# Mixer weights cast on the way in by GpSimd's DMAs, and the first norm's weight multiplied into h

## The chip, the cores and the metric

The kernel runs on all 8 cores of one Trainium2 chip. There is one launch, and the cores exchange nothing. The metric is the device time of the slowest core, in microseconds (us). In the rows PE is TensorE, PEld its weight loads, DVE is VectorE, ACT is ScalarE, POOL is GpSimd and SP is SyncE, which only issues DMAs here.

## What is computed

One layer on x of 4 sequences of 8192 tokens and 1024 features. Cut to what matters:

```
h    = rmsnorm(x, norm_pre_mix)
proj = h @ w_in                                   # 1024 x 4360
aq, ak, av, mq, mk, mv, mo, mi, mf, gates = split(proj)
attn  = sliding_window_attention(rope(aq), rope(ak), av, sinks)        # window 128
mq, mk = silu(causal_depthwise_conv([mq, mk], conv_w, conv_b))
cell  = head_rmsnorm(mlstm_chunkwise(mq, mk, mv, mi, mf), mlstm_head_norm)   # chunks of 128
mlstm = sigmoid(mo) * cell
merged = sigmoid(gates_a) * (attn @ w_attn_branch) + sigmoid(gates_m) * (mlstm @ w_mlstm_branch)
x = x + rmsnorm(merged @ w_out, norm_post_mix)
h2 = rmsnorm(x, norm_pre_ffn);  y = (silu(h2 @ w_gate) * (h2 @ w_up)) @ w_ffn_out
x = x + rmsnorm(y, norm_post_ffn)
```

where rmsnorm(x, g) is x times the reciprocal root of its mean square, times g. All inputs are float32; the matrix products run on bfloat16 operands.

## The kernel before

Each core has half a sequence, 4096 tokens. It needs the state that the recurrent cell has at its start, so it first runs the 4096 tokens ahead of its own through the part that makes this state: the **prefix**, steps s = -2 to 15 of 256 tokens each, from about 17 to 285 us. Then come the core's own tokens through the whole mixer, steps s = 16 to 33 (the **main** steps, about 55 us each when full), and last the feed-forward part, from about 1190 us to the end.

Every engine has a program of its own, written by hand (`pe_mix`, `act_mix`, `dve_mix`, `pool_mix`, `sp_mix`), and works it off in that order; semaphores tie them together. So an instruction that waits holds all that stands behind it on its engine.

A group g is 128 tokens. For each, SP loads xb (`load_x`, three buffers, so a load waits until `h_done` says that a buffer is read), ScalarE sums the squares (`square_x`, line 825), GpSimd makes the reciprocal root (`rstd_x`, lines 1478 and 1479), VectorE multiplies (`head`, line 1082: x times a number per token, into bfloat16 h) and TensorE transposes h (`turn_h`, line 346). A prefix step projects the gates and mk (line 333), VectorE runs the convolution (`conv`, lines 1172 and 1174: 4 instructions), the running maximum (`running_max`, lines 1136 to 1147) and the state (line 1195); `to_spread` writes the small matrix Rm (lines 1152 to 1155), and TensorE's `spread` (line 399) opens the next turn of this loop. GpSimd weighs the values (`weigh_v`, line 1493).

The mixer's weights are float32 in memory and are wanted as bfloat16 in the tile `arena`. SP loads them in pieces of at most 1024 columns by 128 rows into four staging buffers (mergedT, prb and the two xr, which the main steps use later). The first 8 pieces (gates, mk, mv) are cast on VectorE by `load_first`, which stands behind `head(0)` and `head(1)` and ahead of all other work of VectorE. The other 48 are cast on GpSimd by `cast`, two in a prefix step and eight in step 16 (the last eight, all of w_out). The cast of a w_in piece also multiplies by norm_pre_mix (one number per row of w_in, `gpre`); that of w_mlstm_branch by the head norm's weight, that of w_attn_branch by 0.5. A piece's load waits until its buffer has been cast four pieces ago, and TensorE's `weights(key)` waits for a count of casts.

In main steps `cell_floor` (VectorE, lines 1262 and 1263), `cell_scale` (GpSimd, lines 1546 and 1552, output T2g) and `cell_out` (VectorE, line 1273, output mo_out) follow one another; `conv` for the next step stands behind `cell_out` on VectorE. GpSimd also issues 33 DMAs that cast the feed-forward weights from memory to memory (`convert`, line 1539).

Of the kernel before, what the change touches and what calls it, by code (L numbers as in the profile page):

```python
# [46 lines left out]
def build_program():  # L47
# [13 lines left out]
    gains_d = din("gains", [128, 3, D])  # L61
    gpre_d = din("gpre", [128, 8])
# [18 lines left out]
    with ExitStack() as es:  # L81
# [16 lines left out]
        NSTG = 4  # L98
        stg_in = [sem("stg_in%d" % i) for i in range(NSTG)]
        w_cd = sem("w_cast_dve")  # L100
        w_cp = sem("w_cast_pool")
# [71 lines left out]
        with ExitStack() as e1:  # L173
# [18 lines left out]
            qT = carve(4, 2 * T1)  # L192
# [6 lines left out]
            gpre = sb("gpre_s", [128, 8], F32)  # L199
# [18 lines left out]
            junkn = sb("junkn", [128, 4, 128], BF16)  # L218
# [27 lines left out]
            mo_out = sb("mo_out", [128, 512], BF16)  # L246
# [5 lines left out]
            attn_o = sb("attn_o", [128, 512], BF16)  # L252
# [6 lines left out]
            consts = [(gpre, gpre_d), (hng, hng_d), (sinks, sinks_d), (bif, bif_d), (convw, convw_d), (convb, convb_d), (flag, flag_d),  # L259
# [4 lines left out]
            w_end = {}  # L264
            first = []
            for (a, b) in [(C_MI, C_MQ), (C_MK, C_MV), (C_MV, C_MO)]:
                g = max(1, min(4, 1024 // (b - a)))
                for k0 in range(0, 8, g):
                    first.append((Wi[:, :, a:b], w_in_v[:, k0:k0 + g, W_COL[a]:W_COL[a] + b - a], k0, g, b - a))
                w_end[a] = (w_cd, len(first))  # L270
            later = []
            for (a, b) in [(C_AQ, C_AK), (C_AK, C_MI), (C_MQ, C_MK), (C_MO, C_GA), (C_GA, C_GA + 512), (C_GM, C_GM + 512),
                           (C_GA + 512, C_GM), (C_GM + 512, INW)]:
                g = max(1, min(4, 1024 // (b - a)))
                for k0 in range(0, 8, g):
                    later.append((Wi[:, :, a:b], w_in_v[:, k0:k0 + g, W_COL[a]:W_COL[a] + b - a], k0, g, b - a, "in"))
                w_end[a] = (w_cp, len(later))
            for (name, dst, src, nk) in (("ab", Wab, w_ab, 4), ("mb", Wmb, w_mb, 4), ("o", Wo, w_o, 8)):
                sv = src.rearrange("(kc p) n -> p kc n", p=128)
                for kc in range(nk):  # L280
                    later.append((dst[:], sv[:, kc:kc + 1, :], kc, 1, D, name))
                w_end[name] = (w_cp, len(later))
            NF, NL = len(first), len(later)

            load_at = {}
            left = NL
            for s in range(-2, NP):
                k = min(left - 8, 2)
                load_at[s] = (NL - left, NL - left + k)
                left -= k  # L290
            load_at[NP] = (NL - left, NL)

            def stage(i, g, w):
                return stg[i % NSTG][:, 0:g * w].rearrange("p (a b) -> p a b", a=g)

# [3 lines left out]
            def qtok(g):  # L299
                return slice((g % 4) * 128, (g % 4) * 128 + 128)  # L300
# [4 lines left out]
            def pe_mix(e):  # L305
# [18 lines left out]
                def weights(key):  # L324
                    s, v = w_end[key]
                    if v > seen.get(s.name, 0):
                        seen[s.name] = v
                        e.wait_ge(s, v)
# [182 lines left out]
                def branches(t, ob):  # L511
                    if ob == 0:
                        weights("mb")
                        gone(("aoT", 2 * t + 1))
                        gone(("moT", 2 * t + 1))
# [161 lines left out]
            def sp_mix(e):  # L677
# [13 lines left out]
                def load_first(i):  # L691
                    dst, src, k0, g, w = first[i]
                    if i >= NSTG:
                        e.wait_ge(w_cd, i - NSTG + 1)
                    e.dma_start(out=stage(i, g, w), in_=src).then_inc(stg_in[i % NSTG], 16)

                def load_later(j):
                    dst, src, k0, g, w, name = later[j]
                    i = NF + j
                    if j >= NSTG:  # L700
                        e.wait_ge(w_cp, j - NSTG + 1)
                    else:
                        e.wait_ge(w_cd, NF - NSTG + j + 1)
                    e.dma_start(out=stage(i, g, w), in_=src).then_inc(stg_in[i % NSTG], 16)

# [11 lines left out]
                def load_xr(g):  # L717
                    m = g - 2 * NP
                    if m >= 2:
                        e.wait_ge(x_out[m % 2], 16 * (m // 2))  # L720
                    else:
                        e.wait_ge(w_cp, NL)
# [8 lines left out]
                load_first(0)  # L731
# [11 lines left out]
                load_cs(NP)  # L743
                e.dma_start(out=gpost[:], in_=gains_d[:, 0, :]).then_inc(gp_in, 16)
                for j in range(NSTG):
                    load_later(j)
                for s in range(-2, NP):
                    j0, j1 = load_at[s]
                    if 2 * s + 9 <= 2 * NP + 1:
                        load_x(2 * s + 9)  # L750
                    if j0 < j1:
                        load_later(j0 + NSTG)
# [688 lines left out]
            def pool_mix(e):  # L1441
# [149 lines left out]
                for s in range(-2, NP):  # L1591
# [12 lines left out]
                    if j0 < j1:  # L1604
                        cast(j0)
# [466 lines left out]
```

## Time and profile before

| | |
|---|---|
| median of 3 runs | 2124.48 us (2124.27 to 2125.91) |
| the profiled execution | 2126.77 us; span of its slowest core (7) 2125.2 us |
| spans of the eight cores | 2118.9 to 2125.2 us |
| busy share of the span | PE 93%, DVE 47%, POOL 42%, ACT 39% |
| mean granted TensorE clock, core 7 | 0.969 of full |

The profile page holds the profiled execution on the slowest core. Times in the rows count from the start of its span. The granted clock in a row is a share of 2.4 GHz, so that 0.5 is the lower of the two levels, 1.2 GHz. A chain of waits is followed back from the last instruction: each piece is what released the next.

### The profile page before, as it was taken

What the parts mean: (1) busy time and instruction counts of PE and PEld (TensorE: products, weight loads), DVE (VectorE), ACT (ScalarE), POOL (GpSimd) and SP (SyncE); (2) the same over time, 40 slices, a digit from 0 to 9 for tenths busy, and PEclk for the clock granted to TensorE, in tenths of its full rate; (3) what the DMA queues carried; (4) which work ended last, traced back from release to release, by engine and by line L of the source; (5) the groups of instructions that cost most, each with busy time, mean ns of one, the idle gap of its engine ahead of it and who ended that gap; (6) DMA issues with size and microseconds to landing.
All of it is one profiled execution on the core that took longest, in us unless ns stands there. A gap on an engine that the chain in (4) does not pass through costs nothing.

```text
span 2125.2 us, 44446 instructions; the slowest of 8 cores (2118.9 to 2125.2 us)
## 1 busy us (share of the span) xinstructions
PE 1975.7 (93%) x13505; PEld 1141.3 (54%) x13505; DVE 1005.7 (47%) x2552; ACT 838.2 (39%) x1906; POOL 888.7 (42%) x1278
## 2 busy tenths in 40 slices
PE   2787858999999999999999999999999999999998
PEld 1444535666666666666666544444444444444443
DVE  3777766776777767767774221212121222222121
ACT  3677644555555555555554221213122222212111
POOL 2777776666666666666555202020211102020202
PEclk7788878999999999999999999999999999999999
DMA  7545342444444443431221682011121202030201
GB/s 207 152 157 156 114 133 53 81 88 89 84 90 76 91 93 93 93 93 41 73 61 51 207 250 99 21 68 52 50 70 35 85 15 97 9 109 11 80 1 60
DMA packets 102149, 185.23 MB, mean 87 GB/s; under 512 B 8864, under 2 KB 59424, under 8 KB 101792
## 3 DMA queue, kind: packets, MB, share of 16 engines
q1 hardware_dynamic: 76048, 165.09, 24.6%
q0 software_dynamic: 25872, 17.30, 6.6%
q8 instruction: 118, 1.93, 0.4%
q14 instruction: 111, 0.91, 0.1%
HBM read 166.11 MB, written 50.86 MB: 102 GB/s over the span
## 4 chain that ended last, share of the span: by engine, by line
PE 79%; DVE 8%; issue 5%; POOL 3%; ACT 2%; DMA 1%; DVEq 1%; SPq 1%; POOLq 0%; ACTq 0%
PE PS L333 29%; PE PS L1854 29%; PE PS L1897 14%; DVE cacc L1174 2%; PE PS L346 1%; POOL nsc L1546 1%; PE PS L469 1%; DVE cacc L1172 1%; ACT hT L833 1%; PE PS L491 1%; POOL T2g L1552 1%; DMA mergedT<-w_in 1%; PE PS L500 1%; DVE Cst L1195 1%; ACT junkn L915 1%
## 5 line engine op out<-in xcount | busy, mean ns | idle before, releaser
L333 PE MATMUL PS<-hT,arena 128*128 128x256 bf16 (+1 forms) x2816 | 343.2, 276 | 0.6 <-DVE arena L1070 0.5
L1961 DVE TENSOR_TENSOR f_actT<-f_sg,PS 128x512 bf16<-128x512 bf16 x176 | 120.8, 687 | 441.0 <-PE PS L1854 395.7
L333 PE MATMUL PS<-arena,hT 128*128 128x512 bf16 (+2 forms) x1536 | 311.8, 348 | 6.9 <-ACT hT L833 4.4
L1854 PE MATMUL PS<-hT,arena 128*128 128x512 bf16 x1408 | 307.2, 377 | 0.0
L1854 PE MATMUL PS<-f_h2T,arena 128*128 128x512 bf16 x1408 | 306.5, 379 | 0.0
L1897 PE MATMUL PS<-arena,f_actT 128*128 128x512 bf16 x1408 | 305.2, 379 | 0.0
L333 PEld LDWEIGHTS PS<-hT,arena 128*128 128x128 bf16 x2816 | 272.0, 99 | 55.5 <-issue 14.1
L1925 ACT ACTIVATE f_sg<-PS 128x512 bf16<-128x512 f32 x176 | 104.2, 596 | 347.8 <-PE PS L1854 346.8
L1897 PEld LDWEIGHTS PS<-arena,f_actT 128*128 128x128 bf16 x1408 | 137.8, 98 | 166.1
L1854 PEld LDWEIGHTS PS<-f_h2T,arena 128*128 128x128 bf16 x1408 | 137.3, 98 | 163.3
L1854 PEld LDWEIGHTS PS<-hT,arena 128*128 128x128 bf16 x1408 | 134.2, 96 | 165.2
L333 PEld LDWEIGHTS PS<-arena,hT 128*128 128x128 bf16 x1536 | 138.4, 104 | 131.1 <-issue 38.1
L1972 DVE SCALAR_TENSOR_TENSOR f_r<-PS,f_yst,f_gains 128x512 f32<-128x512 f32 x64 | 45.1, 747 | 283.3 <-POOL f_yst L1829 283.3
L1821 POOL TENSOR_SCALAR f_hst<-f_hst 128x1 f32<-128x1 f32 x28 | 5.3, 190 | 384.7 <-ACT f_h L1908 384.7
L1827 POOL TENSOR_TENSOR f_yst<-f_yst 128x1 f32<-128x1 f32 x32 | 6.2, 193 | 359.2 <-ACT f_h L1940 359.2
L1174 DVE SCALAR_TENSOR_TENSOR cacc<-PS,convw_s,cacc 128x256 f32<-128x256 f32 x288 | 139.3, 484 | 31.1 <-DVE cacc L1174 0.5
L1940 ACT ACTIVATE f_h<-PS 128x512 bf16<-128x512 f32 x64 | 38.2, 597 | 275.3 <-PE PS L1897 275.3
L866 ACT ACTIVATE arena<-PS 128x512 bf16<-128x512 f32 x128 | 76.4, 597 | 176.6 <-PE PS L333 175.7
L333 PE MATMUL PS<-arena 128*128 128x256 bf16 x1024 | 132.9, 273 | 0.0
L1562 POOL TENSOR_TENSOR mergedT<-prb 128x256 bf16<-128x256 f32 x128 | 93.9, 738 | 74.1 <-DVE prb L1284 73.9
L333 PE MATMUL PS<-arena,mergedT 128*128 128x512 bf16 x512 | 115.6, 379 | 3.1 <-POOL mergedT L1562 3.1
L1284 DVE SCALAR_TENSOR_TENSOR prb<-arena,PS 128x512 f32<-128x512 bf16 x128 | 87.3, 684 | 59.3 <-PE PS L333 53.6
(170 smaller groups left out, 2879.7 us busy)
## 6 DMA issues: line engine op xcount, KB each, us to landing
arena<-w_bf SPq DMA_DIRECT2D x33, 512.0 KB, 9.4
xb<-xp SPq DMA_DIRECT2D x32, 512.0 KB, 3.9
xb<-xm SPq DMA_DIRECT2D x32, 512.0 KB, 4.7
xr<-xm SPq DMA_DIRECT2D x32, 512.0 KB, 6.8
out<-xr SPq DMA_DIRECT2D x32, 512.0 KB, 5.6
f_xr<-out SPq DMA_DIRECT2D x32, 512.0 KB, 4.1
out<-f_xr SPq DMA_DIRECT2D x32, 512.0 KB, 2.7
f_xh<-out SPq DMA_DIRECT2D x28, 512.0 KB, 6.4
```

What stands on the lines that cost most here:

```text
L333: ins = e.matmul(out_ap, lhsT=l, rhs=r, start=(i == 0), stop=(i == n - 1))
L346: ins = e.transpose(B[:, k * 128:(k + 1) * 128], h_sb[g % 2][:, k * 128:(k + 1) * 128], idb[:])
L866: e.activation(out=tg[i % 2][:], in_=P[:, 0:2 * T1], func=AF.Tanh, scale=0.5).then_inc(f, 1)
L1174: ins = STT(out=y, in0=P[:, 1 + j:1 + j + T1], scalar=convw[:, m, j:j + 1], in1=y, op0=ALU.mult, op1=ALU.add)
L1284: STT(out=pr[i % 2], in0=tg[i % 2][:], scalar=1.0, in1=P[:, :], op0=ALU.add, op1=ALU.mult).then_inc(f, 1)
L1562: TT(out=mergedT[:, ob, :], in0=pr[i % 2][:, 0:T1], in1=pr[i % 2][:, T1:2 * T1], op=ALU.add).then_inc(mg_done, 1)
L1854: ins = e.matmul(RING[u % NR], lhsT=l, rhs=r, start=(i == 0), stop=(i == n - 1))
L1897: ins = e.matmul(RING[u % NR], lhsT=actT[:, jb, c * 128:(c + 1) * 128], rhs=Wfo[:, jb, nh * 512:(nh + 1) * 512], start=(jb == 0), stop=(jb ...
L1925: e.activation(out=sg[jb % 2][:], in_=RING[u % NR], func=AF.Silu).then_inc(rfree[u % NR], 1)
L1940: e.activation(out=h2[:, nh * 512:(nh + 1) * 512], in_=RING[u % NR], func=AF.Square, accum_out=yst[:, g % 8, nh:nh + 1]).then_inc(yssq, 1)
L1961: e.tensor_tensor(out=actT[:, jb, :], in0=sg[jb % 2][:], in1=RING[u % NR], op=ALU.mult).then_inc(rfree[u % NR], 1)
L1972: e.scalar_tensor_tensor(out=r2[nh], in0=RING[u % NR], scalar=yst[:, g % 8, 3:4], in1=gains2[:, 1, nh * 512:(nh + 1) * 512], op0=ALU.mult, ...
```

## The change

GpSimd's DMA queue casts float32 to bfloat16 while it copies, so each weight piece but those of w_mlstm_branch goes by one DMA from memory straight to its place in `arena` (`load_w16`): 7 pieces ahead of everything else on GpSimd, then 40 in threes, one at the head and two at the end of each prefix step, until step 11. Staging loads by SP, `load_first` on VectorE and `cast` on GpSimd are gone. w_mlstm_branch still goes through the four staging buffers, all loaded at the start, and is multiplied on GpSimd (`scale_mb`) in steps 1 to 4. norm_pre_mix now lies in a 128 x 1024 tile and is multiplied into h by `head`, which becomes an instruction with two tensor inputs. The factor 0.5 moves into the head norm's weight, rstd_o and the post-norm's weight (one more VectorE instruction in `scale_out(32)`). Each weight key has a semaphore of its own. To make room, qT halves, attn_o and mo_out move into `arena`, and ScalarE's junkn goes (junko is shared, with two waits of ScalarE on its own counts).

```diff
-                for i in range(1, NSTG):
-                    load_first(i)
+                e.dma_start(out=gpre[:], in_=gains_d[:, 3, :]).then_inc(gpre_in, 16)
                 load_x(2)
-                for i in range(NSTG, NF):
-                    load_first(i)
                 load_x(3)
                 load_x(4)
                 load_cs(NP - 1)
                 load_cs(NP)
+                for i in range(4):
+                    e.dma_start(out=stg[i], in_=w_mb_v[:, i, :]).then_inc(mb_in[i], 16)
...
-                    TS(out=h_sb[g % 2][:], in0=xb[g % 3][:], scalar1=xrs[:, g % 4:g % 4 + 1], scalar2=None, op0=ALU.mult).then_inc(h_done, 1)
+                    if g == 0:
+                        e.wait_ge(gpre_in, 16)
+                    STT(out=h_sb[g % 2][:], in0=xb[g % 3][:], scalar=xrs[:, g % 4:g % 4 + 1], in1=gpre[:], op0=ALU.mult, op1=ALU.mult).then_inc(h_done, 1)
...
+                        after(TS(out=gpost[:], in0=gpost[:], scalar1=0.5, scalar2=None, op0=ALU.mult))
...
+                def load_w16(i):
+                    if i < len(w_pieces):
+                        key, dst, src = w_pieces[i]
+                        e.dma_start(out=dst, in_=src).then_inc(w_sem[key], 16)
+
+                def scale_mb(k):
+                    e.wait_ge(mb_in[k], 16)
+                    TS(out=Wmb[:, k, :], in0=stg[k], scalar1=hng[:, k:k + 1], scalar2=None, op0=ALU.mult).then_inc(mb_done, 1)
...
+                for i in range(NF):
+                    load_w16(i)
                 e.memset(nhalf[:], -0.5)
...
                 def square_n(g):
                     m = g - 2 * NP
+                    if sq_o[0]:
+                        e.wait_ge(o_ssq, sq_o[0])
```

VectorE at the start, from the first two heads on, before:

```order
L1082 TENSOR_SCALAR arena<-xb,xrs 128x1024 x2
L1070 TENSOR_SCALAR arena<-mergedT,gpre_s 128x8 x4
L1070 TENSOR_SCALAR arena<-prb,gpre_s 128x8 x4
L1070 TENSOR_SCALAR arena<-xr,gpre_s 128x256 x8
L1070 TENSOR_SCALAR arena<-mergedT,gpre_s 128x512 x2
L1070 TENSOR_SCALAR arena<-prb,gpre_s 128x512 x2
L1070 TENSOR_SCALAR arena<-xr,gpre_s 128x512 x4
L1104 TENSOR_TENSOR gb<-PS,bif_s 128x8 x2
L1172 TENSOR_SCALAR cacc<-PS,convw_s,convb_s 128x256
```

and now (line numbers are the changed kernel's; 1050 is `head`, 1072 the gates, 1140 and 1142 the convolution):

```order
L1050 SCALAR_TENSOR_TENSOR arena<-xb,xrs,gpre_s 128x1024 x2
L1072 TENSOR_TENSOR gb<-PS,bif_s 128x8 x2
L1140 TENSOR_SCALAR cacc<-PS,convw_s,convb_s 128x256
L1142 SCALAR_TENSOR_TENSOR cacc<-PS,convw_s,cacc 128x256 x3
L1050 SCALAR_TENSOR_TENSOR arena<-xb,xrs,gpre_s 128x1024
```

The 24 casts of `load_first` are gone from between the heads and the first gates.

GpSimd in one prefix step, from its first cast to its last, before (1466 is the cast, 1493 `weigh_v`, 1483 copies three columns between the hT tiles):

```order
L1466 TENSOR_SCALAR arena<-mergedT,gpre_s 128x512 x2
L1493 TENSOR_TENSOR arena<-arena,ew 128x4x129
L1478 TENSOR_SCALAR xrs<-xst 128x1
L1479 TENSOR_TENSOR xrs<-xrs,nhalf 128x1
L1483 COPY hT<-hT 128x8x4
L1493 TENSOR_TENSOR arena<-arena,ew 128x4x129
L1466 TENSOR_SCALAR arena<-prb,gpre_s 128x512 x2
```

and the same stretch now (1455 is `weigh_v`, 1429 the issue of a casting DMA; the third of the three is the next step's first):

```order
L1455 TENSOR_TENSOR arena<-arena,ew 128x4x129
L1440 TENSOR_SCALAR xrs<-xst 128x1
L1441 TENSOR_TENSOR xrs<-xrs,nhalf 128x1
L1445 COPY hT<-hT 128x8x4
L1455 TENSOR_TENSOR arena<-arena,ew 128x4x129
L1429 DMA arena<-w_in 128x2x512 x3
```

Two casts went, and three DMA issues came.

GpSimd in step 16, between the last mask of the attention and `cell_scale`, before (1517 masks, 1470 casts w_out):

```order
L1517 AFFINE_SELECT arena<-arena 128x512
L1470 TENSOR_SCALAR arena<-mergedT 128x1024
L1470 TENSOR_SCALAR arena<-prb 128x1024
L1470 TENSOR_SCALAR arena<-xr 128x1024 x2
L1478 TENSOR_SCALAR xrs<-xst 128x1
L1479 TENSOR_TENSOR xrs<-xrs,nhalf 128x1
L1546 TENSOR_TENSOR nsc<-nsc,nhalf 128x4
L1552 TENSOR_SCALAR T2g<-tmo,nsc 128x128 x4
```

and now:

```order
L1479 AFFINE_SELECT arena<-arena 128x512
L1440 TENSOR_SCALAR xrs<-xst 128x1
L1441 TENSOR_TENSOR xrs<-xrs,nhalf 128x1
L1508 TENSOR_TENSOR nsc<-nsc,nhalf 128x4
L1514 TENSOR_SCALAR T2g<-tmo,nsc 128x128 x4
```

The four casts ahead of `rstd_x` and `cell_scale` are gone.

## Rows read from the trace of the kernel before

**Rows 1.** Windows: us, busy us of each engine (instructions), granted clock, DMA share, GB/s

```profile
0.00:50.00 50.00, 10.65 (x95) 8.12 (x96) 18.20 (x65) 13.43 (x20) 11.17 (x25) 0.78 0.80 209
147.45:161.08 13.63, 10.76 (x89) 6.38 (x89) 10.74 (x36) 9.77 (x18) 10.43 (x12) 0.88 0.49 155
300.00:350.00 50.00, 29.34 (x207) 15.87 (x206) 29.56 (x82) 18.16 (x55) 37.00 (x37) 0.76 0.22 66
400.00:450.00 50.00, 49.30 (x443) 35.36 (x444) 36.08 (x99) 25.72 (x70) 32.20 (x49) 1.00 0.42 91
```

**Rows 2.** The chain of waits, 22 to 58 us: start us, us, what

```profile
26.44 14.14 DMA mergedT<-w_in
40.77 3.10 POOL arena L1466 x2
45.03 1.21 DVE arena L1082
```

**Rows 3.** Timeline of PE, start: start us, us, what [idle before <-releaser]

```profile
21.66 3.27 PE L333 MATMUL PS<-hT,arena 128*128 128x260 bf16 x16 [0.54 <-DVE arena L1070]
```

**Rows 4.** Timeline of DVE, 33 to 39 us

```profile
33.35 0.54 DVE L1172 TENSOR_SCALAR cacc<-PS,convw_s,convb_s 128x256 f32<-128x256 f32 x1
...
38.52 0.16 DVE L1129 COPY ab<-PS 128x8 f32<-128x8 f32 x1
```

**Rows 5.** DMA queues of the page: packets, MB, share of 16 engines' span

```profile
q1 hardware_dynamic: 76048, 165.09, 24.6%
q0 software_dynamic: 25872, 17.30, 6.6%
```

**Rows 6.** DMA issues, 0 to 60 us: KB each, median us to landing

```profile
xb<-xp SPq DMA_DIRECT2D x9, 512.0 KB, 6.0
```

**Rows 7.** Tile w_bf: GpSimd's DMA issues, duration ns min/median/max, and landing

```profile
L1539 POOL DMA_DIRECT2D w_bf<-w_fi x22: 839/863/1039, 362.8 to 745.7; - x22
...
DMA to landing us min/median/max: 5.3/8.0/14.1
```

**Rows 8.** Lines 1082 and 1080 on VectorE: duration ns min/median/max

```profile
L1082 DVE TENSOR_SCALAR arena<-xb,xrs x64: 740/755/1471, 16.3 to 1029.5; 128x1024 bf16<-128x1024 f32 x64
...
L1080 DVE SCALAR_TENSOR_TENSOR arena<-xb,xrs x4: 1279/1285/1612, 1070.4 to 1138.6; 128x1024 bf16<-128x1024 f32 x4
```

**Rows 9.** Timeline of DVE in one prefix step, 147 to 162 us

```profile
149.79 1.19 DVE L1082 TENSOR_SCALAR arena<-xb,xrs 128x1024 bf16<-128x1024 f32 x1
152.23 0.54 DVE L1172 TENSOR_SCALAR cacc<-PS,convw_s,convb_s 128x256 f32<-128x256 f32 x1 [1.25 <-PE PS L333]
...
154.65 0.76 DVE L1082 TENSOR_SCALAR arena<-xb,xrs 128x1024 bf16<-128x1024 f32 x1
...
158.43 0.59 DVE L1140 TENSOR_TENSOR hp<-mst,hp 4x1 f32<-4x1 f32 x1
```

**Rows 10.** Groups by form, DVE, 90 to 240 us: busy us, mean ns, idle

```profile
L1140 DVE TENSOR_TENSOR hp<-mst,hp 4x1 f32<-4x1 f32 x21 | 6.8, 324 | 2.4 <-DVE mst L1147 0.3
```

**Rows 11.** Timeline of POOL in the same prefix step

```profile
156.62 3.27 POOL L1466 TENSOR_SCALAR arena<-prb,gpre_s 128x512 bf16<-128x512 f32 x2
```

**Rows 12.** Timeline of POOL, step 16

```profile
303.45 5.50 POOL L1470 TENSOR_SCALAR arena<-xr 128x1024 bf16<-128x1024 f32 x2
...
309.91 1.02 POOL L1546 TENSOR_TENSOR nsc<-nsc,nhalf 128x4 f32<-128x4 f32 x1
```

**Rows 13.** Timeline of DVE, step 16

```profile
304.62 0.16 DVE L1263 SCALAR_TENSOR_TENSOR nsc<-nsc,nst 128x4 f32<-128x4 f32 x1
```

**Rows 14.** Timeline of PE, step 16

```profile
313.79 0.58 PE L447 MATMUL PS<-idb_s,mo_out 128*128 128x128 bf16 x4 [11.25 <-DVE mo_out L1273]
```

**Rows 15.** Timeline of DVE in one main step, 400 to 457 us

```profile
417.24 0.75 DVE L1273 TENSOR_TENSOR mo_out<-T2g,PS 128x256 bf16<-128x256 bf16 x2 [0.22 <-PE PS L333]
...
430.57 0.69 DVE L1284 SCALAR_TENSOR_TENSOR prb<-arena,PS 128x512 f32<-128x512 bf16 x1 [1.95 <-PE PS L333]
```

**Rows 16.** Waits of PE, 380 to 1090 us: us in total, times, longest

```profile
PE PS L469 <- DVE cacc L1174: 3.0, 13, 0.6
```

More of the change, by code:

```diff
@@ L60, in build_program @@
     w_fo = din("w_fo", [DFF, D])
-    gains_d = din("gains", [128, 3, D])
-    gpre_d = din("gpre", [128, 8])
+    gains_d = din("gains", [128, 4, D])
     hng_d = din("hng", [128, 4])
@@ L97, in build_program @@
         x_out = [sem("x_out%d" % i) for i in range(2)]
[L98 to L101, printed above, removed]
+        gpre_in = sem("gpre_in")
+        mb_in = [sem("mb_in%d" % i) for i in range(4)]
+        mb_done = sem("mb_done")
+        w_sem = {k: sem("w_" + n) for k, n in ((C_MI, "if"), (C_MK, "mk"), (C_MV, "mv"), (C_AK, "akv"), (C_AQ, "aq"), (C_MQ, "mq"), (C_MO, "mo"),
+                                               (C_GA, "ga0"), (C_GM, "gm0"), (C_GA + 512, "ga1"), (C_GM + 512, "gm1"), ("ab", "ab"), ("o", "o"))}
         x_ssq = sem("x_ssq")
@@ L278, in build_program @@
[L278 to L290, printed above, removed]
@@ L291, in build_program, with pieces @@
-            load_at[NP] = (NL - left, NL)
-            def stage(i, g, w):
-                return stg[i % NSTG][:, 0:g * w].rearrange("p (a b) -> p a b", a=g)
+            w_mb_v = w_mb.rearrange("(kc p) n -> p kc n", p=128)
+            w_pieces = []
+            w_count = {}
+            def pieces(key, dst, a, w, src, c):
+                nk = dst.shape[1]
+                g = max(1, min(nk, 1024 // w))
+                for k0 in range(0, nk, g):
+                    w_pieces.append((key, dst[:, k0:k0 + g, a:a + w], src[:, k0:k0 + g, c:c + w]))
+                    w_count[key] = w_count.get(key, 0) + 16
@@ new lines, in build_program @@
+            for a, w in ((C_MI, 8), (C_MK, 256), (C_MV, 512)):
+                pieces(a, Wi, a, w, w_in_v, W_COL[a])
+            NF = len(w_pieces)
+            for a, w in ((C_AK, 256), (C_AQ, 512), (C_MQ, 256), (C_MO, 512), (C_GA, 512), (C_GM, 512)):
+                pieces(a, Wi, a, w, w_in_v, W_COL[a])
+            pieces("ab", Wab, 0, D, w_ab.rearrange("(kc p) n -> p kc n", p=128), 0)
+            for a in (C_GA + 512, C_GM + 512):
+                pieces(a, Wi, a, 512, w_in_v, W_COL[a])
@@ L296, in tok @@
+            pieces("o", Wo, 0, D, w_o.rearrange("(kc p) n -> p kc n", p=128), 0)
             def tok(g):
@@ L324, in weights @@
                 def weights(key):
[L325 to L328, printed above, removed]
+                    if key not in seen:
+                        seen[key] = True
+                        if key == "mb":
+                            e.wait_ge(mb_done, 4)
+                        else:
+                            e.wait_ge(w_sem[key], w_count[key])
                 def group(out_ap, pairs):
@@ L512, in branches @@
                     if ob == 0:
+                        weights("ab")
                         weights("mb")
@@ L775, in sp_mix @@
                         load_cs(s + 2)
-                    if s == NP:
-                        for j in range(load_at[s][0] + NSTG, NL):
-                            load_later(j)
                     if s == NT + 1:
@@ L1063, in gone @@
                     e.wait_ge(free[b], u + 1)
-                def load_first():
-                    for i, (dst, src, k0, g, w) in enumerate(first):
-                        e.wait_ge(stg_in[i % NSTG], 16 * (i // NSTG + 1))
-                        v = stage(i, g, w)
-                        for j in range(g):
-                            ins = TS(out=dst[:, k0 + j, :], in0=v[:, j, :], scalar1=gpre[:, k0 + j:k0 + j + 1], scalar2=None, op0=ALU.mult)
-                        ins.then_inc(w_cd, 1)
                 def head(g):
@@ L1313, in dve_mix @@
                 head(1)
-                load_first()
                 for s in range(-2, NP):
@@ L1603, in pool_mix @@
                         rstd_x(2 * nx)
[L1604 to L1605 removed]
+                    if 1 <= s < 5:
+                        scale_mb(s - 1)
                     if b:
@@ L1615, in pool_mix @@
                         weigh_v(2 * s + 1)
-                    for j in range(j0 + 1, j1):
-                        cast(j)
+                    load_w16(w0 + 1)
+                    load_w16(w0 + 2)
                     if main:
@@ L1637, in pool_mix @@
                         residual(2 * w)
-                    if s == NP:
-                        for j in range(load_at[s][0], load_at[s][0] + 4):
-                            cast(j)
                     if o:
@@ L1686, in pool_mix @@
                         floor_w(u)
-                    if s == NP:
-                        for j in range(load_at[s][0] + 4, load_at[s][1]):
-                            cast(j)
                     if c:
```

89 lines of the change are left out of this document (23 added, 66 removed).

## The prediction

> **What bounds the kernel now.** I read the windows first, to see where TensorE is not the limit. In a full main step it is busy 49.30 of 50 us at full clock; in the first 50 us it is busy only 10.65, and between 300 and 350 us, the step that joins prefix and main part, 29.34 [rows 1]. So the change can win or lose in three places: the start, the prefix and that step. In full main steps it can only lose, and the feed-forward part has no weight cast on the way in and no head that changes.
>
> The start: the chain of waits runs through one transfer of a w_in piece, in flight for 14.14 us, the GpSimd cast that waits for it, and the fourth `head`, at 45.03 [rows 2]. The DMA engines are busy for 0.80 of that stretch, at 209 GB/s [rows 1]. TensorE has finished the first mk product by about 24.9 [rows 3], yet VectorE begins the convolution only at 33.35 [rows 4], since the casts of `load_first` stand ahead of it.
>
> The prefix: a step takes 13.63 us, in which VectorE and TensorE are busy 10.74 and 10.76 [rows 1]. VectorE's long stretch runs from the convolution at 152.23 past the second head at 154.65 to the running maximum at 158.43 [rows 9]; TensorE's `spread` waits for its end. The first head, at 149.79, has 1.25 us of idle behind it. GpSimd's casts, 3.27 us for two, lie beside this [rows 11].
>
> The step that joins: four w_out casts end on GpSimd at about 309, `cell_scale` begins at 309.91 [rows 12] although its input was ready at 304.78 [rows 13], and TensorE waits 11.25 us for mo_out [rows 14].
>
> **The change part by part.** The sum is made against the profiled execution, 2126.77 us (span 2125.2), which is 2.3 above the median of the runs.
>
> *Start, -14 (-18 to -6).* Without `load_first`, VectorE can begin when the first half of the mk product is there: 21.66 + 3.27/2 = 23.3 [rows 3]. From the convolution to the last of this work it took 33.35 to 38.68, 5.33 us [rows 4]; with 0.53 for the slower third head that ends at 29.1. The reciprocal root for the fourth head no longer stands behind a cast, so the fourth head starts at about 29.1 rather than 45.03 [rows 2], 16 us earlier. GpSimd's seven issues ahead of everything cost at most 7 x 1.04 = 7.3 us [rows 7], while the first head, which waits for GpSimd's root, stood at 16.3 [rows 8]: nothing. What I take off is shared DMA time: an xb tile takes 6.0 us to land already [rows 6], and gpre (512 KB instead of 4) and the seven pieces now stand beside the first of them. A third of one such landing, 2 us, is an estimate: 16 - 2 = 14. The upper end, 18, is the 16 and 2 more, if the steps behind also gain from transfers that are no longer in flight for 14 us; the lower end is the second rival's.
>
> *Prefix, +2.7 (-5 to +8).* `head` becomes an instruction with two tensor inputs. The same operation on the same shape stands in the last heads: median 1.285 us against 0.755, so +0.53 each [rows 8]. The first head of a step is covered by the 1.25 us of idle [rows 9]. The second stands in VectorE's stretch: +0.53 in 15 steps. In return GpSimd no longer casts beside that stretch. The line-1140 instruction, 4 by 1 numbers, takes 0.324 on average and 0.59 beside a cast [rows 9 to 11]; undisturbed I take 0.15, near the shortest small instruction shown (0.16) [rows 4]. Two in a step: -0.35. Net +0.18 x 15 = 2.7. The upper end is the full 0.53 x 15 = 8; the lower is a relief of twice 0.35 plus a little more elsewhere in the stretch, -0.35 x 15 = -5. On GpSimd two pairs of casts, 6.5 us, give way to three issues of 0.84 to 1.04, 2.5 to 3.1 us [rows 7, 11]: shorter, and GpSimd is not on the chain there: 0. If cover fails for the first head, it costs at most another 8; that is the third rival.
>
> *The joining step, -6 (-9 to -3).* With no w_out casts `cell_scale` can start at 304.78 rather than 309.91: -5.1 [rows 12, 13]. About 0.9 more comes from what stood beside the casts on VectorE ahead of it and from an earlier cast of the same kind. TensorE's hole of 11.25 [rows 14] is larger than that, so all of it can be used; next late is the scaling itself and mo_out behind it. The lower end: the 0.53 of two heads and something else that was hidden, halving the gain; the upper: the hole goes to 2.
>
> *Main steps, +4 (0 to +7).* In steps 17 to 29 the first head of a step precedes mo_out, where VectorE has 0.22 us of idle; the second precedes merging, with 1.95 [rows 15]. So the second is covered, and the first pushes what follows by 0.53 - 0.22 = 0.31. Line 469 of TensorE (the attention's scores, in a buffer that the convolution, behind mo_out on VectorE, has to free) already waits for VectorE 13 times, 3.0 us in all [rows 16], so it has no slack: 0.31 x 13 = 4. Bounds: covered 0, uncovered 0.53 x 13 = 7.
>
> *Nothing:* one VectorE instruction that halves gpost; w_mlstm_branch by four GpSimd casts instead of four, from buffers that are filled at the start; a semaphore for each key; ScalarE's two waits on its own counts, which lie behind its own next instruction in order; the moved tiles. If the last two are not covered, I put 1 us on them together, within the ranges above.
>
> Sum: -14 + 2.7 - 6 + 4 = -13.3, so 2113.5 for such an execution and 2111 for the median. Its own range, with ends that don't all fall together: 2102 to 2119.
>
> **The rivals.**
>
> *The DMA engines are the limit at the start.* All queues share 16 engines. SP's queue moved 165.09 MB in 24.6% of the span, 523 us, so 316 GB/s; GpSimd's casting queue 17.30 MB in 6.6%, 140 us, so 2.1 us for a weight piece of 0.26 MB as it is written [rows 5]. By 45 us some 12 or 13 pieces (27 us) and 7.7 MB on SP's queue (24 us: nine xb tiles of 512 KB [rows 6], gpre, four staged pieces of w_mlstm_branch, some 0.4 MB of small ones) are wanted: 51 us of engine time, more than there is. For it speaks that the engines were busy 0.80 of the stretch before [rows 1]; against it that not all of this is wanted before the fourth head. The start then gains 6: 2119. The Trainium skill, "DMA: Bandwidth & Descriptors", section "Issuing engines are not separate DMA queues", says the same as a rule: a second issuing engine saves issue time alone, and the transfers interleave on the same engines.
>
> *The heads are covered.* The DVE stretch has more relief than I count, and TensorE's matmuls carry the main steps: -14 - 5 - 6 + 0 = -25, so 2099. For it: the 0.59 beside a cast; against it: the 13 waits of line 469 [rows 9, 16].
>
> *Slower: each longer head is on the path.* 64 heads changed, +0.53 each is +34; less the 20 of start and joining step, +14: 2138. It decides from 20/0.53 = 38 heads on the path. Heads would also be dearer where GpSimd reads beside them: the longest of the four took 1.612 [rows 8]. Against it: idle behind the first head of a step in the prefix and behind the second in main steps [rows 9, 15], which covers about half, 32. The Trainium skill, "SBUF — State Buffer", section "Who interferes with whom", has it that a VectorE instruction with two inputs in SBUF contends with a GpSimd one that reads there; on that rule every head beside `weigh_v` or `cell_scale` would go to the longer time, 0.33 more than the median, and with it 64 heads would cost 55 at the very most.
>
> *GpSimd is held up by its own issues.* If one issue blocked until landing, 8.0 us in the median [rows 7], three (24) would outlast a step's 13.63 and pace 13 steps: 13 x 10 = 130 slower. Against it: those issues last 0.84 in the same group.
>
> **How the numbers follow.** Forecast 0.56, DMA limit 0.16, heads covered 0.14, every head on the path 0.10, held up 0.04. About 0.2%, 4.2 us, is what a measurement of this kernel can tell from no change: faster is below 2120.3, slower above 2128.7. The forecast is faster but for 0.02 of it (same), heads covered is faster wholly, the DMA limit faster in 0.10 and same in 0.06; the other two are slower: faster 0.54 + 0.14 + 0.10 = 0.78, same 0.08, slower 0.14. The range, 2097 to 2125, takes in the forecast, the covered heads down to just under their middle, and the DMA limit with 6 us of its heads' upper bound; it leaves out the slower cases and the tails.
>
> **What would show it.** Start: the fourth head at 29 to 31 and no transfer of 14 us on the chain; with the DMA limit instead, a DMA share close to 1 in the first 50 us, and heads that wait for xb or gpre. Prefix: `spread` about 14 us earlier from the first full step on, and a period of 13.8 instead of 13.63; a period above 14 would be the slower case, below 13.5 the covered heads. Joining step: TensorE's wait for mo_out about 5 instead of 11.25. Main steps: line 469 waiting about 0.3 us longer each time. The prediction is wrong if weights arrive after TensorE asks for them: a wait of `weights` on a casting DMA anywhere past the second step.

## The result and the profile after

The changed kernel takes 2144.0 us (2143.96 to 2146.72) against 2124.5 of the kernel before: ratio 1.0094, 95% interval 1.0075 to 1.0114. It is slower by 0.9%, where 2111 and a range up to 2125 were forecast. These and all later times are medians of executions in which neither die ran at a lower clock than the other.

Four marks of TensorE's program cut the span into stages: the first `spread`, the last `spread` of the prefix, the first and the last transpose of mo_out. Means of the eight cores, in us:

| | until the first spread | prefix | joining step | main steps | rest | span |
|---|---|---|---|---|---|---|
| before | 48.4 | 225.7 | 36.4 | 839.1 | 972.3 | 2121.9 |
| after | 47.3 | 241.8 | 33.8 | 844.8 | 972.4 | 2140.2 |
| difference | -1.1 | +16.1 | -2.6 | +5.7 | +0.1 | +18.3 |
| forecast | -14 | +2.7 | -6 | +4 | 0 | -13.3 |

So the start gave almost nothing and the prefix lost. The rows below are of core 7, the core of the rows of before. Windows of the changed kernel, with the columns of [rows 1]; the second is three prefix steps:

```profile
0.00:50.00 50.00, 12.39 (x106) 9.85 (x107) 14.18 (x43) 14.89 (x24) 14.59 (x34) 1.00 0.86 173
149.96:194.03 44.07, 36.36 (x265) 20.82 (x265) 34.31 (x104) 29.86 (x54) 18.93 (x30) 0.73 0.60 122
300.00:350.00 50.00, 33.51 (x256) 19.17 (x255) 34.08 (x97) 21.98 (x60) 20.68 (x33) 0.81 0.12 35
400.00:450.00 50.00, 48.24 (x424) 32.68 (x422) 36.02 (x96) 27.08 (x72) 31.51 (x48) 1.00 0.43 90
```

In the first 50 us the DMA engines are busier than before (0.86 against 0.80) and move less (173 GB/s against 209, [rows 1]). The prefix steps take 14.69 each here and their granted clock is 0.73, where the step of [rows 1] had 13.63 and 0.88.

**The start.** The chain of waits, then timelines of SP and VectorE:

```profile
12.41 11.86 DMA hsel_s<-hsel
```

```profile
12.41 0.73 SPq L710 DMA_DIRECT2D hsel_s<-hsel  x1
```

```profile
24.38 0.17 DVE L1275 TENSOR_SCALAR convw_s<-convw_s 128x16 f32<-128x16 f32 x1 [22.56 <-DMA hsel_s<-hsel]
...
28.99 1.29 DVE L1050 SCALAR_TENSOR_TENSOR arena<-xb,xrs,gpre_s 128x1024 bf16<-128x1024 f32 x1 [3.81 <-POOL xrs L1441]
...
42.49 1.27 DVE L1050 SCALAR_TENSOR_TENSOR arena<-xb,xrs,gpre_s 128x1024 bf16<-128x1024 f32 x1
```

The last constant, 1 KB, takes 11.86 us to land, and the four computing engines wait for it; in the kernel before it was issued at 9.38 and took 2.3. GpSimd's seven pieces lie ahead of it on the DMA engines (that they are the cause is shown below, under "Constants first"). The first head starts at 28.99 (before: 16.3, [rows 8]), the fourth at 42.49 (before: 45.03, [rows 2]; forecast: 29.1). From the first head to the fourth it is 13.5 us instead of 28.7, so what the absent `load_first` saves is real; but it begins 12.7 us late. Behind the third head the chain waits for data once more, for the tile of a later head:

```profile
40.28 13.18 DMA xb<-xp
```

**A prefix step.** TensorE before, where the eight matmuls are the mk product:

```profile
158.62 1.06 PE L333 MATMUL PS<-hT,arena 128*128 128x260 bf16 x8
161.08 0.58 PE L399 MATMUL PS<-Rm,sel_s 128*128 128x20 f32 x2 [1.40 <-DVE Rm L1155]
```

Then TensorE, VectorE and GpSimd of the changed kernel, in this order:

```profile
153.75 1.94 PE L324 MATMUL PS<-hT,arena 128*128 128x260 bf16 x8
...
161.46 0.30 PE L406 MATMUL PS<-arena,ktm 128*64 128x129 bf16 x4 [1.09 <-DVE Cst L1163]
...
162.55 0.37 PE L396 MATMUL PS<-idb_s,arena 128*128 128x128 bf16 x2 [0.50 <-DVE hp L1105]
...
163.10 1.89 PE L324 MATMUL PS<-hT,arena 128*128 128x260 bf16 x8
...
169.15 1.14 PE L324 MATMUL PS<-hT,arena 128*128 128x260 bf16 x8
...
183.34 1.06 PE L324 MATMUL PS<-hT,arena 128*128 128x260 bf16 x8
```

```profile
152.29 1.27 DVE L1050 SCALAR_TENSOR_TENSOR arena<-xb,xrs,gpre_s 128x1024 bf16<-128x1024 f32 x1
155.87 0.54 DVE L1140 TENSOR_SCALAR cacc<-PS,convw_s,convb_s 128x256 f32<-128x256 f32 x1 [2.30 <-PE PS L324]
...
158.33 1.28 DVE L1050 SCALAR_TENSOR_TENSOR arena<-xb,xrs,gpre_s 128x1024 bf16<-128x1024 f32 x1
159.53 1.27 DVE L1150 SCALAR_TENSOR_TENSOR arena<-ctanh,cacc 128x256 bf16<-128x256 bf16 x1
160.72 0.59 DVE L1163 SCALAR_TENSOR_TENSOR Cst<-Cst,fs,PS 128x129 f32<-128x129 f32 x2
161.24 0.41 DVE L1150 SCALAR_TENSOR_TENSOR arena<-ctanh,cacc 128x256 bf16<-128x256 bf16 x1
```

```profile
154.97 1.05 POOL L1455 TENSOR_TENSOR arena<-arena,ew 128x516 bf16<-128x516 bf16 x1 [4.62 <-ACT arena L807]
...
158.47 2.05 POOL L1455 TENSOR_TENSOR arena<-arena,ew 128x516 bf16<-128x516 bf16 x1 [1.32 <-ACT arena L807]
```

A step has two mk products of eight matmuls. The one ahead of `spread` (163.10) takes 1.89 us in each of the three steps: the lower of the two levels, 1.2 GHz, where it took 1.06 before. The one behind `spread` takes 1.94, 1.14 and 1.06; VectorE waits 2.30 us for the first of these. TensorE is busy 36.36 us in three steps, 12.12 a step, where it was 10.76 for the same matmuls [rows 1]: 1.36 more, and the step is 1.06 longer. The second `weigh_v` of a step takes 2.05 on GpSimd here, beside the second head and a line-1150 instruction, and between 1.05 and 2.05 in the eleven steps of the table below; the first one, beside neither, takes 1.05. The line-1150 instruction beside it takes 1.27, the other one 0.41. The Trainium skill, "SBUF — State Buffer", section "Who interferes with whom", states the rule: a VectorE instruction with two inputs in SBUF contends with a GpSimd one that reads there; these rows agree.

**The joining step.** TensorE, before and then after:

```profile
277.83 4.88 PE L333 MATMUL PS<-arena,hT 128*128 128x512 bf16 x16
...
287.39 0.61 PE L469 MATMUL PS<-kT,arena 64*128 64x256 bf16 x8
```

```profile
289.99 6.37 PE L324 MATMUL PS<-arena,hT 128*128 128x512 bf16 x16
...
302.80 0.61 PE L460 MATMUL PS<-kT,arena 64*128 64x256 bf16 x8
...
324.22 1.01 PE L438 MATMUL PS<-idb_s,arena 128*128 128x128 bf16 x8 [6.39 <-DVE arena L1241]
```

The hole ahead of mo_out went from 11.25 [rows 14] to 6.39, as forecast. But the way from the last `spread`'s product to the scores went from 9.56 to 12.81, so that two thirds of the gain on this core are spent ahead of it. The granted clock on that way is 0.86 before and 0.65 after.

**Main steps.** TensorE's wait for the scores' buffer, between 380 and 1100 us:

```profile
PE PS L460 <- DVE cacc L1142: 8.3, 13, 0.6
```

It was 3.0 in 13 [rows 16]: 0.41 more each time, where 0.31 was forecast.

### The profile page after: what moved, and what is told of

It is laid out like the page before. It is cut to its first block, busy times and chain, and to the rows that moved or that the text cites. A ratio compares the mean times of both kernels' runs of the same rounds, so it can differ in the third digit from the quotient of the medians.

```text
span 2145.2 us, 44316 instructions; the slowest of 8 cores (2136.8 to 2145.2 us)
## 1 busy us (share of the span) xinstructions
PE 1993.0 (93%) x13505; PEld 1145.5 (53%) x13505; DVE 1031.2 (48%) x2529; ACT 840.0 (39%) x1906; POOL 816.4 (38%) x1249
## 4 chain that ended last, share of the span: by engine, by line
PE 80%; DVE 8%; issue 5%; ACT 3%; POOL 2%; DMA 1%; DVEq 1%; SPq 0%; POOLq 0%; ACTq 0%
PE PS L324 30%; PE PS L1813 28%; PE PS L1856 14%; DVE cacc L1142 2%; DVE arena L1150 1%; PE PS L460 1%; POOL nsc L1508 1%; PE PS L337 1%; PE PS L482 1%; ACT arena L793 1%; ACT hT L801 1%; DMA xb<-xp 1%; DVE cacc L1140 1%; PE PS L491 1%; PE PS L478 1%
## 5 line engine op out<-in xcount | busy, mean ns | idle before, releaser
L324 PE MATMUL PS<-hT,arena 128*128 128x256 bf16 (+1 forms) x2816 | 354.4, 281 | 0.1
L324 PE MATMUL PS<-arena,hT 128*128 128x512 bf16 (+2 forms) x1536 | 317.1, 352 | 3.9 <-ACT hT L801 3.1
L324 PEld LDWEIGHTS PS<-hT,arena 128*128 128x128 bf16 x2816 | 277.0, 101 | 59.8 <-issue 15.6
L1813 PEld LDWEIGHTS PS<-hT,arena 128*128 128x128 bf16 x1408 | 134.2, 96 | 165.2
L1455 POOL TENSOR_TENSOR arena<-arena,ew 128x516 bf16<-128x516 bf16 x64 | 91.2, 1425 | 133.1 <-ACT arena L807 131.0
```

The lines of the kernel that those rows point to most:

```text
L324: ins = e.matmul(out_ap, lhsT=l, rhs=r, start=(i == 0), stop=(i == n - 1))
L1455: TT(out=Vp[g % 2][:, :, 0:129], in0=mvb[g % 2][:, :, 0:129], in1=bc(ew[t % 2][:, 0, c * 4:c * 4 + 4], 2, 129), op=ALU.mult).then_inc(vp_d ...
L1813: ins = e.matmul(RING[u % NR], lhsT=l, rhs=r, start=(i == 0), stop=(i == n - 1))
```

## The experiments

One figure needs a correction: the kernel before has 52 weight pieces, 8 by `load_first` and 44 by `cast` (36 in the prefix, 8 in step 16), not 56 and 48. No term rests on it.

In the table, a step is the mean of eleven prefix steps, the fourth to the fourteenth, and the clock is their granted clock. Stages as above.

| kernel | time | step | clock | first spread | prefix | main |
|---|---|---|---|---|---|---|
| before | 2124.5 | 13.67 | 0.87 | 48.4 | 225.7 | 839.1 |
| after | 2144.0 | 14.96 | 0.75 | 47.3 | 241.8 | 844.8 |
| after, short heads | 2119.3 | 13.49 | 0.87 | 47.0 | 224.3 | 836.0 |
| after, first head short | 2137.2 | 14.96 | 0.75 | 47.2 | 242.3 | 838.5 |
| before, long heads | 2159.2 | 15.45 | 0.72 | 51.1 | 247.7 | 846.4 |
| after, constants first | 2139.8 | 14.95 | 0.75 | 37.3 | 247.2 | 844.6 |
| after + matmuls | 2125.8 | 13.07 | 1.00 | 48.8 | 218.9 | 845.1 |
| before + matmuls | 2119.8 | 13.10 | 1.00 | 50.1 | 217.7 | 837.9 |
| after, short heads + matmuls | 2104.1 | 12.05 | 1.00 | 47.5 | 205.9 | 838.0 |

**Short heads in the changed kernel.**

```diff
-STT(out=h_sb[g % 2][:], in0=xb[g % 3][:], scalar=xrs[:, g % 4:g % 4 + 1], in1=gpre[:], op0=ALU.mult, op1=ALU.mult)
+TS(out=h_sb[g % 2][:], in0=xb[g % 3][:], scalar1=xrs[:, g % 4:g % 4 + 1], scalar2=None, op0=ALU.mult)
```

> The changed kernel with its 64 heads as before: x times one number per token, so that norm_pre_mix is left out of h. All DMAs, moved tiles and semaphores stay. Theory 'heads': the longer head is what the prefix and the main steps pay for, by itself and through TensorE's clock. Then a prefix step is back from a mean of 14.96 us to 13.4-13.7 at a granted clock of 0.86-0.88, TensorE's wait ahead of line 460 falls from 8.9 us to about 3, and the time is 2117 to 2123. Rival 'queue': GpSimd's casting DMAs (their issues, their traffic, the moved tiles) slow the prefix; then a step stays above 14.5 and the time above 2135.

2119.0 and 2119.7 us; the prefix falls by 17.5 us to 224.3, against 225.7 before the change. The heads it is; casting DMAs, moved tiles and semaphores cost the prefix no more than the absent casts give back.

**Long heads in the kernel before.**

```diff
-TS(out=h_sb[g % 2][:], in0=xb[g % 3][:], scalar1=xrs[:, g % 4:g % 4 + 1], scalar2=None, op0=ALU.mult)
+STT(out=h_sb[g % 2][:], in0=xb[g % 3][:], scalar=xrs[:, g % 4:g % 4 + 1], in1=xb[g % 3][:], op0=ALU.mult, op1=ALU.max)
```

> The kernel before with the longer head alone: h is the larger of x r and x, instead of x r, one VectorE instruction with two tensor inputs on the same shape. Weights are staged and cast as before. Theory 'heads': a prefix step goes from 13.65 us at a clock of 0.88 to 14.7-15.2 at 0.72-0.80, and the time from 2124.5 to 2140-2150. Rival 'queue': a step stays within 0.2 us of 13.65, main steps alone lose some 4 us, and the time is 2124 to 2132.

Ratio 1.0158 (1.0138 to 1.0178): worse than expected, a step of 15.45 us. Windows over three steps:

```profile
156.32:202.89 46.57, 37.72 (x264) 21.35 (x265) 36.71 (x104) 30.04 (x54) 32.75 (x34) 0.72 0.46 136
```

The head alone makes the clock fall to 0.72, with staging and casts as they were. Beside the casts it costs 22.0 us of prefix; without them 17.5.

**Constants first.**

```diff
-for i in range(NF):
-    load_w16(i)
 e.memset(nhalf[:], -0.5)
...
 e.wait_ge(prep_p, 1)
+for i in range(3):
+    load_w16(i)
 rstd_x(0)
 rstd_x(1)
+for i in range(3, NF):
+    load_w16(i)
```

> The changed kernel with GpSimd's first seven casting DMAs issued behind the constants' arrival: the gates' and mk's three ahead of the first two roots, mv's four behind them. Theory 'constants wait': in the changed kernel the seven pieces fill the DMA engines and the constants land at 23.8 instead of 11.8. Now they land at 12-13, the first head starts at 16-19 instead of 28.4, the first spread stands at 37-41 instead of 48, and the time falls by 7 to 11, to 2133-2138. Rival 'bytes': the same bytes are wanted by then in any order; the first spread stays at 46 or later and the time at 2142 or more.

Timeline of VectorE, then the chain:

```profile
11.20 0.17 DVE L1275 TENSOR_SCALAR convw_s<-convw_s 128x16 f32<-128x16 f32 x1 [9.39 <-DMA hsel_s<-hsel]
...
16.21 1.28 DVE L1050 SCALAR_TENSOR_TENSOR arena<-xb,xrs,gpre_s 128x1024 bf16<-128x1024 f32 x1 [4.21 <-POOL xrs L1441]
```

```profile
29.25 18.59 DMA xb<-xp
```

The seven pieces did delay the constants: these land at 11.2, the first head is at 16.21 and the first spread 10 us earlier, where 'bytes' had it at 46 or later. But an xb tile behind the third head now takes 18.59 us to land, and more than half of the 10 us is lost again in the second step: 2139.8, between the two forecasts, ratio 1.0067 (1.0047 to 1.0087).

**Extra matmuls.** Six, six, four and six of them stand ahead of `spread`, of `turn_ab`, of the second `turn_mk` and of the first `state_in`:

```diff
+def fill(n):
+    for i in range(n):
+        e.matmul(PS[6][:, 0:128], lhsT=idb[:], rhs=idb[:], start=True, stop=True)
...
 if 0 <= s + 1:
+    fill(6)
     spread(s + 1)
```

> The changed kernel with 22 extra TensorE matmuls of 128x128 in each prefix step, ahead of four of its waits, into a PSUM bank that the prefix does not use; their result is never read. Theory 'clock': a good part of what a prefix step lost is TensorE at its lower clock after the longer waits on VectorE. Then the granted clock of the prefix rises from 0.75 to over 0.85, a step falls from 14.96 to 13.8-14.3 and the time by 9 to 16, to 2129-2136. Rival 'direct': the heads and what stands behind them on VectorE set the step; the clock rises but a step stays within 0.3 of 14.96 or grows by the extra matmuls, and the time is 2141-2150.

2125.8, ratio to the kernel before 1.0002 (0.9991 to 1.0013): the matmuls, whose result nobody reads, take back 18 us, more than expected. Windows over three steps, and a piece of TensorE's timeline:

```profile
155.20:194.16 38.96, 31.28 (x331) 21.02 (x331) 34.02 (x104) 29.62 (x54) 20.13 (x31) 1.00 0.78 144
```

```profile
201.92 0.50 PE L335 MATMUL PS<-idb_s 128*128 128x128 bf16 x6
203.18 0.31 PE L410 MATMUL PS<-arena,ktm 128*64 128x129 bf16 x4 [0.76 <-DVE Cst L1171]
...
204.74 1.05 PE L324 MATMUL PS<-hT,arena 128*128 128x260 bf16 x8
```

The clock is 1.00, and the mk product takes 1.05 instead of 1.89. VectorE's wait for that product is gone; it runs from the running maximum through both convolutions with no idle time above 0.24.

**The first head short.**

```diff
+if g % 2 == 0:
+    TS(out=h_sb[g % 2][:], in0=xb[g % 3][:], scalar1=xrs[:, g % 4:g % 4 + 1], scalar2=None, op0=ALU.mult).then_inc(h_done, 1)
+    return
 STT(out=h_sb[g % 2][:], in0=xb[g % 3][:], scalar=xrs[:, g % 4:g % 4 + 1], in1=gpre[:], op0=ALU.mult, op1=ALU.mult).then_inc(h_done, 1)
```

> The changed kernel with the first head of each pair of groups (even g) as before, without norm_pre_mix; the second keeps its two tensor inputs. The prediction held the first head of a prefix step to be covered by 1.25 us of VectorE's idle time. Theory 'cover': a prefix step stays at 14.7 us or more; only the main steps gain, some 4 us, and the time is 2139 to 2143. Theory 'no cover': VectorE's idle time comes from TensorE's lower clock and not from spare time, so the first head costs as much as the second; a step falls to 13.9-14.4, about half way to the 13.49 of the kernel with both heads short, and the time to 2126-2134.

'Cover' is right for the prefix of the changed kernel: a step stays at 14.96 and the prefix at 242.3. Main steps gain 6.3 us, more than its 4, and the wait ahead of the scores is back:

```profile
PE PS L460 <- DVE cacc L1145: 3.3, 13, 0.6
```

So the second head of a step alone costs the prefix 18.0 us (242.3 against 224.3 with both short), and the first head costs the main steps 6. The time, 2137.2, is 1.0050 (1.0033 to 1.0067) of the kernel before.

**Extra matmuls in the kernel before.** The same `fill`.

> The kernel before with the same 22 extra TensorE matmuls in each prefix step. Theory 'clock': the kernel before, too, loses time in its prefix to the lower clock; the granted clock goes from 0.88 to 1.00, a step from 13.65 to 12.0-12.5, and the time to 2100-2110. The distance to the changed kernel with the same matmuls (a step of 13.0) is then the price of the heads at full clock, 0.6-1.0 a step. Rival 'repair': the extra matmuls only give back what the longer heads' waits cost; here a step stays within 0.3 of 13.65 and the time within 4 us of 2124.5.

2119.8, ratio 0.9953 (0.9908 to 0.9997); the medians beside one another, 2119.8 and 2126.5, are 0.3% apart. The clock is 1.00, but a step falls only to 13.10, neither to 12.0-12.5 nor as little as 'repair' had it: it meets that of the changed kernel with the same matmuls.

```profile
153.89:193.04 39.15, 30.87 (x331) 20.97 (x331) 33.33 (x104) 29.62 (x54) 32.02 (x34) 1.00 0.53 162
```

**Short heads and extra matmuls in the changed kernel.** The first edit and `fill`.

> The changed kernel with the extra matmuls and its 64 heads as before (norm_pre_mix left out of h). At full clock a prefix step took 13.07 us in the changed kernel and 13.05 in the kernel before, both with the extra matmuls. If that is the heads' price and the relief of the casts, both about 1.1, in balance, a step now is 11.9-12.1 at a clock of 1.00, the prefix is some 17 us shorter than in the changed kernel with the extra matmuls, main steps gain 5 more, and the time is 2103 to 2107 against 2126. Rival: at full clock the heads are mostly covered and the extra matmuls themselves set the step; it stays above 12.7 and the time above 2112.

2104.1, ratio 0.9896 (0.9873 to 0.9918); three steps in 35.62 us:

```profile
153.50:189.12 35.62, 30.69 (x330) 21.00 (x331) 30.16 (x104) 29.42 (x54) 17.39 (x31) 1.00 0.77 160
```

At full clock the longer heads cost 13.07 - 12.05 = 1.02 us a step, about what both heads are longer (2 x 0.53). All else that the change did, the absent casts above all, saves 13.10 - 12.05 = 1.05. The two cancel. Where the casts help can be seen on VectorE, with casts (the kernel before with the matmuls) and then without:

```profile
169.28 1.19 DVE L1090 TENSOR_SCALAR arena<-xb,xrs 128x1024 bf16<-128x1024 f32 x1
...
176.68 0.50 DVE L1148 TENSOR_TENSOR hp<-mst,hp 4x1 f32<-4x1 f32 x1
```

```profile
167.43 0.74 DVE L1058 TENSOR_SCALAR arena<-xb,xrs 128x1024 bf16<-128x1024 f32 x1
...
173.71 0.15 DVE L1116 TENSOR_TENSOR hp<-mst,hp 4x1 f32<-4x1 f32 x1
```

The first head of a step is 0.45 shorter without a cast beside it, and the small instruction 0.35.

**A better version: w_out alone by casting DMAs.** Before, with `fill`; the eight w_out pieces leave `cast`:

```diff
+if 5 <= s < 13:
+    e.dma_start(out=Wo[:, s - 5:s - 4, :], in_=w_o_v[:, s - 5:s - 4, :]).then_inc(w_o16, 16)
...
-if s == NP:
-    for j in range(load_at[s][0], load_at[s][0] + 4):
-        cast(j)
```

> The same, and w_out alone by eight casting DMAs from GpSimd's queue, one in each of the steps 5 to 12; all other weights staged, scaled and cast as before, short heads. Theory 'joining step': TensorE's wait for mo_out in step 16 falls from 11.25 to about 6 as in the changed kernel (6.4), and the time is 4 to 6 us below that of the extra matmuls alone. Rival 'elsewhere': the wait falls but work ahead of it comes later, or the issues slow the prefix; the time is within 2 us of it.

2114.9, ratio 0.9946 (0.9931 to 0.9962), 4.9 us below the matmuls alone. The hole in step 16:

```profile
299.51 0.59 PE L454 MATMUL PS<-idb_s,mo_out 128*128 128x128 bf16 x4 [5.80 <-DVE mo_out L1286]
```

The joining step's gain is kept: that stage takes 31.6 us, where the matmuls alone had 37.9 and the kernel before 36.4.

**Both roots ahead of the first cast**, besides:

```diff
-if j0 < j1:
+if j0 < j1 and s > -2:
     cast(j0)
...
-for j in range(j0 + 1, j1):
+for j in range(j0 + (s > -2), j1):
     cast(j)
```

> The kernel before with the extra matmuls and w_out by casting DMAs, and in its first prefix step GpSimd's first cast stands behind both roots and no longer between them. The start of the kernel before waited on the chain for a w_in transfer of 14.14 us, that cast of 3.1 and then the fourth head. If that order alone held the fourth head, it stands at 38-39 instead of 43-45, where VectorE has finished its own casts and convolution, the first spread is 4 to 7 us earlier, and the time falls from 2115 to 2108-2111. Rival: what comes next is late anyway (the second step's tiles, the casts that now end later); the first spread is earlier but the second is not, and the time is 2113 or more.

2110.2, ratio 0.9930 (0.9906 to 0.9954). The fourth head is at 38.44 and the first spread 5.3 us earlier (44.7 against 50.0), and the prefix behind it is no longer than it was (218.1 against 217.8):

```profile
38.44 0.74 DVE L1095 TENSOR_SCALAR arena<-xb,xrs 128x1024 bf16<-128x1024 f32 x1
```

**The changed kernel mended: matmuls and constants first together.**

> The changed kernel with the extra matmuls and with the first seven pieces issued behind the constants. If the gains of the two add up, 2126 falls by the 4 to 6 us that the second gave alone, to 2119-2122. If the start is limited by the bytes that are wanted by the second step (there an xb tile took 18.6 us to land), the gain is under 2 us: 2124-2127.

2119.0, ratio 0.9963 (0.9949 to 0.9978). The gains add up as expected, though the second step still waits for a tile, in the chain:

```profile
30.66 16.23 DMA xb<-xp
```

**Later pieces, besides.** `scale_mb` moves to the steps 6 to 9 with them.

```diff
-w0 = NF + 3 * (s + 2)
+w0 = NF + 3 * s
...
+if s == 3:
+    for i in range(4):
+        e.dma_start(out=stg[i], in_=w_mb_v[:, i, :]).then_inc(mb_in[i], 16)
+    e.dma_start(out=gpost[:], in_=gains_d[:, 0, :]).then_inc(gp_in, 16)
```

> The changed kernel with the extra matmuls and the first seven pieces behind the constants; besides, the other 40 pieces start two steps later (three in each of the steps 0 to 13) and the four staged loads of w_mlstm_branch and that of gpost stand in step 3 instead of at the start. Theory 'bytes': in the kernel without this the second prefix step takes 16 to 20 us since an xb tile lands 16 us after its issue, beside transfers that nobody wants yet. Then that step takes 12 to 14 us, and the time falls from 2119 to 2112-2115. Rival: that tile is late for another reason (its buffer comes free late); the step stays above 16 and the time at 2118 or more.

2113.2 (2110.5 to 2116.0), ratio 0.9942 (0.9924 to 0.9959). The second step takes 12.2 to 12.7 us instead of 16 to 20: what held that tile were transfers that nobody wanted yet (the later pieces and the five loads moved at once; which of them held it more is not told apart). On four cores (0, 2, 3 and 7) the five loads do the same to one or two steps behind them, on core 3:

```profile
106.81 16.64 DMA xb<-xp
```

**One load a step.** The four loads in the steps 2 to 5, gpost's in step 13.

> The same kernel as the one with late pieces, but the four staged loads of w_mlstm_branch stand one in each of the steps 2 to 5 and that of gpost in step 13. In the one with late pieces the five loads of step 3 made an xb tile land 16.6 us after its issue and one step take 15 to 17 us on the slower cores. If it was these loads, no step from the third on is above 13.9, the slowest core's last spread of the prefix falls from 261 to 253-256, and the time from 2110-2115 to 2106-2110. Rival: the casting pieces alone crowd the tile; a step of 15 us stays, somewhere else, and the time within 2 us.

2112.3, ratio 0.9938 (0.9919 to 0.9958). The long step is gone on all cores, but the time stays within 2 us, the rival's figure though not its reason: as a mean of the cores the prefix gains only 0.5 us (218.2 against 218.7), and the joining step takes 1.0 more (33.9 against 32.9); why was not followed. This version and the one with the roots first are 0.6 and 0.7% faster than the kernel before, and differ by less than their intervals.

## Why the prediction was wrong

The failing steps are the start and the prefix. By terms:

- **Start, -14 forecast, -1.1 measured.** The step that failed is the 2 us for shared DMA time, with "nothing" for GpSimd's issues. The sum priced the seven pieces beside xb's landing alone; their traffic delays the constants, on which the engines wait, by 12.6 us (landed at 24.3 instead of 11.7). With the constants first the first spread is at 37.3, 11 us ahead of the kernel before. The rival of the DMA limit had the right resource: its sign, a head that waits for xb, is on the chain of the changed kernel (13.18 us), and with the constants first the tile takes 18.59 us and the second step gives back over half of the gain.
- **Prefix, +2.7 forecast, +16.1 measured.** That the first head is covered held (short or long, 14.96). That the second lies on VectorE's stretch held. What failed is the net of +0.53 and -0.35 a step: it took for granted that TensorE's time stays. The clock went from 0.87 to 0.75 and the same matmuls took longer; with the extra matmuls, at 1.00 in both kernels, the difference of the two prefixes is 218.9 - 217.7 = 1.2 instead of 16.1. So by this comparison 14.9 of the 16.1 are the clock. Both parts of the sum were mis-sized too, 1.02 for heads and 1.05 for what the change relieves at full clock; that they cancel nearly as they did on paper is luck. One part of the relief was in the rows: the first head took 1.19 us, beside a cast that ran from 148.20 to 151.44, and the second 0.76 [rows 9]; the sum left that out.
- **The cover itself.** The 1.25 us of idle [rows 9] was not spare time of VectorE but TensorE at its lower clock: at 1.00 it vanishes, and there the two heads of a step cost 1.02 us together, so the first is no longer covered.
- **Joining step, -6 forecast, -2.6 measured.** The hole fell by 4.86, as forecast; what the sum left out is the way to the scores, 2.4 us longer from the last `spread` on as a mean of the cores: 16 matmuls that took 4.88 take 6.37, at a lower granted clock. With the first head alone short that way takes 9.73 us at 0.86 on core 7, but with both short 12.62 at 0.64; so the clock makes the difference there, and what sets it in this step was not found.
- **Main steps, +4 forecast, +5.7 measured**: right in place and in the wait, 0.41 instead of 0.31 each time. That the total comes near is in part luck: with both heads short the main steps take 836.0 to 838.0 us, so the heads cost 7 to 9, and the rest of the change gives 1 to 3 back.
- **Nothing** for the feed-forward part: held, +0.1.

The slower rival, 2138 with 64 heads on the path, came nearest in time, for another reason: in the prefix the first head of each step is covered, and the two together cost 14.96 - 13.49 = 1.47 us a step, most of it by way of the clock.

That the clock costs the time is shown, and that the second head lowers it. Not tested is why the second head does. TensorE does not wait longer for it: by the waits between 100 and 270 us, 31.4 us in 11.3 steps after and 34.0 in 12.4 before, 2.8 and 2.7 a step. They stand elsewhere: 1.09 and 0.50 us close ahead of the mk product, while before most of it stood ahead of `spread` (1.4 us), behind that product. The Trainium skill, "TensorE: Matmul & The Clock Gate", section "A second HAM failure mode: psum-queue depth-cycling", has it that small waits between groups of matmuls can make the clock swing between its two levels, with the matmuls at full speed in between; the 1.94, 1.14 and 1.06 of one and the same product, in steps of the changed kernel that follow one another, agree.

## What to carry to other kernels

Where a row shows a granted clock below 1.00, TensorE's durations are not constants: here an instruction of another engine that became 0.53 us longer cost 1.5 us a step. Idle time of an engine that waits for TensorE at the lower clock is cover only as long as the clock stays there. A few matmuls in TensorE's waits tell which it is, and may pay by themselves. Transfers that are issued earlier than they are wanted delay the small ones on which everything waits: order the start by who is waited for, and put the bulk behind it.

## What the runs showed that was not expected

- A transfer of 1 KB took 11.86 us to land behind seven casting pieces (six of them write 256 KB each), and SP's own issue of such a transfer rose from 0.43 to 0.73 us.
- 22 matmuls of 128 columns a step raised the granted clock from 0.75 to 1.00 and shortened the changed kernel by 0.9%; in the kernel before, from 0.87 to 1.00, by 0.3 to 0.5%. With them in both, the change still loses 6.0 us (2125.8 against 2119.8; 2.8 as a mean of the cores' spans), and the largest term is the main steps, 845.1 against 837.9.
- `weigh_v` on GpSimd takes up to 2.05 us beside the longer head and the instruction behind it, 1.05 beside neither, and that instruction 1.27 instead of 0.41. The 1.27 is also seen with short heads (in the changed kernel with short heads and in the kernel before with extra matmuls), beside `weigh_v`.
